# Another order of ScalarE's and VectorE's steps in an attention stage, and an early weight conversion dropped

### What does this kernel compute?

```python
def sb_core(q, k, v, q_pos, k_pos):
    z = jnp.einsum('bqhd,bkhd->bhqk', q, k) * SB_SCALE
    mask = k_pos[None, :] < q_pos[:, None]
    log_keep = jnp.where(mask, jax.nn.log_sigmoid(-z), 0.0)
    after = lax.cumsum(log_keep, axis=3, reverse=True) - log_keep
    w = jnp.where(mask, jnp.exp(jax.nn.log_sigmoid(z) + after), 0.0)
    return jnp.einsum('bhqk,bkhd->bqhd', w.astype(v.dtype), v)
# 16 heads of 64; the new streams also attend to 1,024 cached frames each
```

### What does the change do?

In the attention stage the calls of ScalarE and VectorE are put in another order; no work is added or taken away, and TensorE's, GpSimd's and SyncE's lists stay as they are. `g` is the number of a pair's unit 0, so `weights(g + 3)` is the weights pass of its unit 3. Before the loop, both engines lose the call that converted the second pair's query unit; it falls to the next call, `cvt_to(first_qk + 2 * i + 4)` in the first pair, which then converts two units. In ScalarE's loop, `weights(g)` goes ahead of `turned(i, 1, 0)`, `exp_ln(g + 5)` ahead of `weights(g + 3)`, `exp_ln(g + 6)` ahead of `turned(i, 2, 1)`, and `exp_ln(g + 8)` ahead of `turned(i, 3, 0)`. In the last pair, the conversion of the output projection's second unit goes ahead of `exp_ln(g + 8)` on ScalarE and ahead of `neg_abs(g + 8)` on VectorE.

```diff
--- before.py
+++ after.py
@@ -1116,8 +1116,6 @@
 
                 for name in OF_NEXT[0:4]:
                     evacuate_event((0, (name,)))
-                    if name == "qB":
-                        cvt_to(first_qk + QK_SLOTS + 1)
                 turned(0, 0, 0)
                 evacuate_event((0, ("kt4",)))
                 for i in range(PAIRS):
@@ -1143,8 +1141,8 @@
                         weights(g - 1)
 
                     exp_ln(g + 2)
+                    weights(g)
                     turned(i, 1, 0)
-                    weights(g)
                     if last:
                         cvt_to(first_out + 1)
 
@@ -1162,13 +1160,13 @@
                     softplus_hi(i, 4)
                     weights(g + 2)
 
+                    exp_ln(g + 5)
                     weights(g + 3)
-                    exp_ln(g + 5)
                     turned(i, 2, 0)
 
                     sample_rows(i, 5)
+                    exp_ln(g + 6)
                     turned(i, 2, 1)
-                    exp_ln(g + 6)
                     weights(g + 4)
 
                     exp_ln(g + 7)
@@ -1179,11 +1177,11 @@
                     if follows:
                         evacuate_event((i + 1, ("kA",)))
                     weights(g + 5)
-
-                    turned(i, 3, 0)
-                    exp_ln(g + 8)
                     if last:
                         cvt_to(first_out + 2)
+
+                    exp_ln(g + 8)
+                    turned(i, 3, 0)
                     weights(g + 6)
                     if follows:
                         evacuate_event((i + 1, ("kB",)))
@@ -1548,11 +1545,11 @@
                     softplus(i, 7)
                     if i < PAIRS - 2:
                         cvt_to(first_qk + 2 * i + 5)
+                    if last:
+                        cvt_to(first_out + 2)
 
                     neg_abs(g + 8)
                     turned(i, 3, 0)
-                    if last:
-                        cvt_to(first_out + 2)
                     sample_sums(i, 8)
                     turned(i, 3, 1)
```

### What does the profiler show before the change?

One profiled execution on the slowest core, in us unless ns is written; L12 is line 12 of the kernel. 1 busy time (PEld: TensorE's weight loads), 2 busy tenths in 40 slices (PEclk: granted clock), 3 DMA queues, 4 the chain that ended last, 5 costly groups with the idle time before them and its releaser, 6 DMA issues.

```text
span 2594.8 us, 37678 instructions
## 1 busy us (share of the span) xinstructions
PE 2547.8 (98%) x16260; PEld 2305.3 (89%) x16260; DVE 1108.4 (43%) x1476; ACT 817.1 (31%) x1272; POOL 142.9 (6%) x199
## 2 busy tenths in 40 slices
PE   8999999989999999999999999999998999999998
PEld 8998998889989988899899988777776899899986
DVE  4223323563222336833232251666665732233267
ACT  4222221132212222522122122666665322122133
POOL 3000000100000000000000001222114000000000
PEclk9999999889999999999999999999999999999999
DMA  5223222322122222332232124677876322232121
GB/s 171 81 61 94 74 69 69 100 74 80 63 78 82 78 77 74 89 90 77 62 93 71 61 73 138 186 216 198 227 205 173 105 84 76 61 98 76 51 93 65
DMA packets 376613, 259.09 MB, mean 100 GB/s; under 512 B 10433, under 2 KB 339137, under 8 KB 376448
## 3 DMA queue, kind: packets, MB, share of 16 engines
q1 hardware_dynamic: 371344, 239.64, 31.8%
q0 software_dynamic: 5104, 17.04, 2.0%
HBM read 248.22 MB, written 8.42 MB: 99 GB/s over the span
## 4 chain that ended last, share of the span: by engine, by line
PE 93%; DVE 4%; ACT 2%; issue 1%; POOL 0%; DVEq 0%; POOLq 0%; ACTq 0%
PE ps L1720 84%; PE ps L511 5%; PE ps L543 2%; PE ps L1777 1%; PE ps L619 1%; DVE stats L1351 0%; DVE x L1385 0%; DVE xt_lo L1409 0%; DVE ring L1341 0%; DVE x L1368 0%; DVE e_act L1366 0%; ACT e_buf L1066 0%; DVE x L1393 0%; DVE e_buf L1456 0%; ACT kc_t L1050 0%
## 5 line engine op out<-in xcount | busy, mean ns | idle before, releaser
L1720 PE MATMUL ps<-xt_hi,ring 128*128 128x384 f32 (+1 forms) x6144 | 1345.5, 310 | 13.5 <-DVE xt_lo L1409 8.2
L1720 PEld LDWEIGHTS ps<-xt_hi,ring 128*128 128x128 f32 x6144 | 1037.2, 190 | 23.1 <-issue 12.0
L1720 PE MATMUL ps<-xt_lo,ring 128*128 128x256 f32 (+1 forms) x3072 | 949.2, 309 | 0.0
L1720 PEld LDWEIGHTS ps<-xt_lo,ring 128*128 128x128 f32 x3072 | 583.7, 190 | 0.2
L1720 PE MATMUL ps<-ring,h_hi 128*128 128x512 f32 x1760 | 548.8, 391 | 0.0
L1007 ACT ACTIVATE ring<-raw 128x1024 fp32r<-128x1024 f32 x326 | 325.2, 1029 | 428.5 <-PE ps L1720 352.2
L1341 DVE TENSOR_TENSOR ring<-raw,ring 128x1024 fp32r<-128x1024 f32 x326 | 383.3, 1203 | 141.3 <-ACT ring L1007 136.7
L1720 PEld LDWEIGHTS ps<-ring,h_hi 128*128 128x128 f32 x1760 | 332.0, 189 | 69.0
L1589 DVE SCALAR_TENSOR_TENSOR act<-act,ps 128x384 f32<-128x384 f32 (+1 forms) x176 | 85.8, 487 | 673.6 <-PE ps L1720 673.6
L1720 PE MATMUL ps<-ring,h_lo 128*128 128x512 f32 x880 | 343.7, 391 | 0.0
L1230 ACT ACTIVATE h_hi<-act 128x384 fp32r<-128x384 f32 (+1 forms) x176 | 83.0, 472 | 631.5 <-DVE act L1589 631.5
(11 more groups left out here) (135 smaller groups left out, 1617.7 us busy)
## 6 DMA issues: line engine op xcount, KB each, us to landing
raw<-in_ffn_w_dram SPq DMA_DIRECT2D x256, 512.0 KB, 4.3
k_raw<-in_cache_k_dram SPq DMA_DIRECT2D x128, 256.0 KB, 4.8
v_raw<-in_cache_v_dram SPq DMA_DIRECT2D x128, 256.0 KB, 4.3
raw<-in_sb_w_in_dram SPq DMA_DIRECT2D x24, 512.0 KB, 5.5
raw<-in_ple_w_gate_dram SPq DMA_DIRECT2D x16, 512.0 KB, 4.6
g_b<-in_ln_g_dram POOLq DMA_DIRECT2D x8, 512.0 KB, 4.4
b_b<-in_ln_b_dram POOLq DMA_DIRECT2D x8, 512.0 KB, 6.0
raw<-in_ffn_w_dram SPq DMA_DIRECT2D x16, 256.0 KB, 3.6
```

The costliest lines, as they stand in the source:

```text
L1720: return pe.matmul(out, w, xx, start=first, stop=last, skip_group_check=True)
```

### What were the times without the change?

| what | us |
|---|---|
| median of 3 runs | 2596.52 (2596.51 to 2596.62) |
| the profiled execution, own time | 2596.52 |
| its span in the trace | 2594.8 |
| TensorE matmul (PE) busy | 2547.8 (98%) |
| VectorE (DVE) busy | 1108.4 (43%) |
| ScalarE (ACT) busy | 817.1 (31%) |
| GpSimd (POOL) busy | 142.9 (6%) |

### What was predicted before the run?

TensorE, busy 46.57 of a pair's 46.8 us, was taken to bound the attention stage. Entry 5.4 plus seven pairs 9.1 minus last pair 1.0 gave 13.5 us more, so about 2610 us, range 2602 to 2617.

### Did it help?

New time over old: 1.0100, so slower.

The changed kernel takes 2622.15 us (median of 5 runs, 2619.40 to 2624.45) against 2596.51 us: 25.6 us or 1.0% slower, ratio 1.0100 with a 95% interval of 1.0086 to 1.0115. The direction was forecast; the size was not. The time forecast was 2610 us with a range up to 2617.

A forecast was written before the change was run, and what follows sets the result against it.

The forecast's parts named there:

- At most 0.23 us can be won in a pair, and every new wait counts whole: Attention pairs: shorter ScalarE or VectorE waits give back at most 0.23 us; each new wait before a matmul adds fully.
- The entry: Stage entry: the next pair's query weight unit is split later, so its projection on TensorE starts 5.4 us later.
- The pairs: 1.3 us each: Loop: ScalarE's new order costs TensorE 1.3 us of waiting a pair, 9.1 us for seven pairs.
- the late weights: Each pair: unit 3's weights end later behind unit 5's Exp and Ln, so the next scores wait 0.6 us.
- the copy behind unit 6's Exp: Each pair: copy of turned keys, freeing a bank for the key projection, goes behind unit 6's Exp and Ln; 0.2 us.
- the copy behind unit 8's Exp: Each pair: the same kind of move of a copy of turned keys at unit 8 costs 0.2 us.
- the copy behind the weights: Each pair: a copy moves behind a weights pass of some 0.5 us, so the bank it frees comes 0.3 us late.
- The last pair gives back 1 us: Last pair, waiting on VectorE and ScalarE: earlier Exp passes and the moved conversion give back perhaps 1 us.

### Why the prediction had the way right and the size wrong

The change made the kernel 1.0% slower (2596.5 to 2622.2 us) because TensorE, which was busy for 46.57 of a pair's 46.80 us, now waits 2.53 us more in a pair, mostly for ScalarE's copies that free PSUM banks, and once for 5.7 us at the stage's entry, for a weight conversion that now comes too late; behind that wait it runs at half its clock for a while. The forecast was 2610 us, half of the loss.

- *At most 0.23 us can be won in a pair, and every new wait counts whole.* Right. A pair grew from 46.80 to 49.33 us, and the four new waits of 0.47, 0.67, 1.01 and 0.38 us add up to 2.53. With the move of unit 5's Exp ahead of unit 3's weights alone, a wait of 0.66 us made the pair 0.57 us longer; the kernel grew by 4.9 us on the median. The order of work on ScalarE, which is busy for 31 us of a pair, decided it. The Trainium skill, "TensorE: Matmul & The Clock Gate", part "Architectural detail: the array is 16× 32×32, not 1× 128×128", calls the queues of ScalarE and VectorE strictly first in, first out. The trace agrees: with the copy behind Exp alone, ScalarE idled 0.47 us in front of Exp, while the copy stood next in its list.

- *The entry: 5.4 us for the conversion that comes too late.* The wait was right: the projection starts 5.35 us later, measured from the stage's first projection (6.49 on the span's clock, less 1.14 that lie ahead of the change). Missing was what follows: behind the wait the granted clock is 0.50 for 4.5 us, the lower of the two levels (1.2 GHz), a pass takes 0.52 instead of 0.33 us, and the projection 6.5 instead of 4.4 us: about 2.2 us more. With 0.5 us for the first pair's copy this makes 8.0 us. Putting back only the early conversion took 7.8 us off, with the wait at 0.34 us and the clock of that projection at 1.00; part of the gain went to another slow stretch, behind a wait of 1.49 us in the first pair, which made that pair 0.7 us longer. The Trainium skill, "Advanced Engine Details and Errata", section "Clock Domains", says that the array's clock is gated to 1.2 GHz when it is idle; the trace agrees, with 0.50 behind a wait of 5.70 us.

- *The pairs: 1.3 us each. This is the step that failed most; it was 2.53.* The four terms in order were 0.6 for the late weights (0.67 measured), 0.2 for the copy behind unit 6's Exp (1.01), 0.2 for the copy behind unit 8's Exp (0.38) and 0.3 for the copy behind the weights (0.47). The second is wrong by a factor of five. It was priced without working. So small a cost would need unit 6's Exp to start earlier once the copy is out of its way. But that Exp waits for VectorE, which fills its buffer only after the sums of unit 5. Three rows of the kernel before, the timeline of DVE and ACT, had shown it: the copy filled the gap while VectorE worked, and Exp came right behind.

```profile
1784.70 1.29 DVE L1456 TENSOR_SCALAR e_buf<-ps 128x512 int32<-128x512 int32 x2
1784.85 0.58 ACT L1050 ACTIVATE kc_t<-ps 128x512 f32<-128x512 f32 x1
1785.42 0.63 ACT L1066 ACTIVATE e_buf<-e_buf 128x512 f32<-128x512 f32 x1
```

  So the copy moves by the whole Exp and Ln, not by a part of them: in the changed kernel it starts 1.2 us behind the start of that Exp, with nothing gained in front. With this swap alone in the kernel before, TensorE waited 1.65 us and the pair took 48.5 us (13.6 us on the median); with only this swap undone in the changed kernel, the wait was gone and the kernel 7.3 us faster. It is the largest single cost in the loop. Its cost depends on the company: 1.65 us alone, 1.01 behind the 0.67 us by which the other swap makes TensorE late.

- *The last pair gives back 1 us.* On balance it gave nothing: its stretch took 50.60 us before and 50.62 after. The waits did shrink, by 0.81 us: TensorE was idle for 7.68 us of the stretch before and for 6.87 after, and with unit 5's Exp moved alone for 6.89. But the same work kept TensorE busy for 43.75 us instead of 42.92, as the stretch behind its longest wait ran at a lower clock: a mean of 0.53 over 5.7 us, against 0.67 over 5.2 us before. So the forecast's gain was there, and a cost that the forecast did not have, the same as at the entry, took it back. That one figure is not steady: with the copy back ahead of unit 6's Exp in the changed kernel the stretch took 48.70 us, and with the copy alone behind it 51.65. The long wait itself stayed. The moved conversion puts VectorE's pass for unit 8 and unit 8's Exp behind it, and the copy of turned keys stands behind that Exp. The timeline after, of DVE, ACT and PE:

```profile
2002.41 1.35 DVE L1339 TENSOR_TENSOR ring<-raw,ring 128x1024 fp32r<-128x1024 f32 x1 [2.13 <-ACT ring L1007]
2003.69 0.68 DVE L1454 TENSOR_SCALAR e_buf<-ps 128x512 int32<-128x512 int32 x1
...
2004.40 0.63 ACT L1066 ACTIVATE e_buf<-e_buf 128x512 f32<-128x512 f32 x1 [2.02 <-DVE e_buf L1454]
...
2005.60 0.58 ACT L1050 ACTIVATE kc_t<-ps 128x512 f32<-128x512 f32 x1
...
2006.32 1.94 PE L543 MATMUL ps<-ident,k_raw 128*128 128x128 f32 x8 [3.78 <-ACT kc_t L1050]
```

  The longest wait of the last pair was 3.76 us before, at the next scores; it is 3.78 us now, one step earlier. The row of the kernel before:

```profile
1982.87 1.41 PE L511 MATMUL ps<-kc_t,q_blk 128*32 128x512 f32 x8 [3.76 <-DVE kc_t L1424]
```

  This was read from the two traces; the moved conversion was not run by itself, nor were the two smaller swaps (0.47 and 0.38 us a pair), whose cost rests on the waits in the timeline alone.

Together: 8.0 for the entry, 17.6 for seven pairs, 0 for the last; the medians differ by 25.6 us. The forecast was 5.4, 9.1 and -1.0.

### What carries over to other kernels?

Where one engine is busy all of a loop, another engine's list is to be ordered by when the full engine next needs each result, and a step that frees a buffer belongs into the gap in which the next step waits for its input anyway. Before moving a step behind another, look at what that other step waits for: if its input comes from a third engine, it doesn't start earlier by being called earlier, and the moved step comes later by all of it. Costs of such moves don't add (1.65 us alone, 1.01 in company), so price them on one common timeline, and check an early call outside the loop for who needs its result first.

### What was not expected of the hardware?

A wait on TensorE can cost more than its length. Behind the wait of 5.70 us the granted clock was 0.50 for 4.5 us and some 2.2 us were lost on top; with the wait at 0.34 us, the same 4.5 us of work ran at 1.00. The waits of 0.38 to 1.01 us, four in each pair, left the clock of a whole pair at 1.00.

The length of one wait did not decide it. At the first pair's totals a wait of 1.49 us was followed by 0.50 for some 3 us in the run with the early conversion put back, and a wait of 1.50 us by 1.00 in the changed kernel. Near the end of the seventh pair two waits of 0.63 and 0.79 us were followed by 0.50 in the run with unit 5's Exp moved alone; 0.64 and 0.79 us at the same place were followed by 1.00 in the kernel before and in the changed one. Differences of about 1 us between single traces can be such a stretch.
